# 108 further matmuls behind the last product of a hybrid attention layer

### Which function is being tuned?

```python
def layer(h, qpos, past, ...):
    xn = rmsnorm(h, norm_g)
    aq, ak, av, agate, iq, ik, iw, cq, ckv, kr, bgate, mg = split_proj(xn @ w_in)
    o_a = dsa_attend(...)                     # sparse attention, branch A
    y_a = (o_a * jax.nn.silu(agate)) @ w_o_a
    o_b = mla_attend(...)                     # latent attention, branch B
    y_b = (o_b * jax.nn.silu(bgate)) @ w_o_b
    g = jax.nn.sigmoid(mg)
    m = g[..., :D_MODEL] * y_a + g[..., D_MODEL:] * y_b
    h = h + m @ w_out                         # 288 tokens x 2048, w_out 2048 x 2048
    return h, ...

y = rmsnorm(h, final_g)
```

### What does the change do?

TensorE's stream gets twelve groups of nine matmuls behind its last product. They write PSUM bank 3. Their stationary operands are slices of `x_hi`/`x_lo` or `w_hi`/`w_lo`, their moving operands slices of `w_hi`/`w_lo` or `x_hi`/`x_lo`; the groups differ in where these slices lie and how far apart, one group has 256 moving columns and the others 288, and one has 96 stationary columns. They carry no wait and raise no semaphore.

```diff
@@ -1071,6 +1071,32 @@
                 last.then_inc(rows_ready, 1)
 
 
+            flat_x = [x[:].rearrange("p k n -> p (k n)") for x in (x_hi, x_lo)]
+            flat_w = [w[:].rearrange("p a n -> p (a n)") for w in (w_hi, w_lo)]
+
+            def again(still, moved, n, at=0, moved_at=(0, 0), step=NTOK, width=P, k_step=P, count=9):
+
+                for i in range(count):
+                    k, by, of = i // 3, i % 3 == 2, i % 3 == 1
+                    first, second = at + k * k_step, moved_at[of] + step * k
+                    nc.tensor.matmul(ps[0:width, 3, 0:n], still[by][:, first:first + width], moved[of][:, second:second + n],
+                                     start=i == 0, stop=True, skip_group_check=True)
+
+            upper = 2048
+            again(flat_x, flat_w, 256, step=512, k_step=NTOK)
+            again(flat_x, flat_w, 288, step=512, k_step=NTOK)
+            again(flat_w, flat_w, 288, moved_at=(upper, upper))
+            again(flat_w, flat_w, 288, moved_at=(upper + 16, upper + 16))
+            again(flat_w, flat_w, 288, moved_at=(upper + 8, upper + 8))
+            again(flat_w, flat_w, 288, moved_at=(upper, upper + 16))
+            again(flat_w, flat_w, 288, moved_at=(upper, upper), step=320)
+            again(flat_w, flat_w, 288, moved_at=(upper + 16, upper + 16), step=320)
+            again(flat_w, flat_w, 288, moved_at=(upper + 32, upper + 32), step=320)
+            again(flat_w, flat_w, 288, moved_at=(upper, upper), step=512)
+            again(flat_w, flat_x, 288, width=96)
+            again(flat_w, flat_x, 288, at=16)
+
+
         @block.scalar
         def _(act):
             def piece_hi(q, it=0):
```

### Where does the old version spend its time?

The page is one execution under the profiler, slowest core; times in us unless marked ns, Lnnn a source line. Parts: engine busy times, 40 slices in busy tenths (PEclk is TensorE's granted clock), DMA queues, the critical chain, the costliest instruction groups (busy, mean ns, idle before and its releaser), DMA issues.

```text
span 809.6 us, 15478 instructions
## 1 busy us (share of the span) xinstructions
PE 797.4 (98%) x6324; PEld 771.8 (95%) x6324; DVE 521.0 (64%) x835; ACT 352.3 (44%) x513; POOL 48.8 (6%) x56
## 2 busy tenths in 40 slices
PE   8999999999999999999999999999999999999995
PEld 7999999999999999999999999999999999988985
DVE  6899857899876475465544444656566666745765
ACT  7844435454444772244433433434433333434443
POOL 2222002122100000000000000000000000100001
PEclk9999999999999999999999999999999999999998
DMA  9965545444533574233765545555545546572423
GB/s 321 361 204 190 171 153 175 157 138 150 186 92 117 198 254 134 92 106 104 240 200 179 160 155 157 159 188 164 162 151 161 161 151 207 187 292 105 159 104 117
DMA packets 114550, 138.98 MB, mean 172 GB/s; under 512 B 2832, under 2 KB 99744, under 8 KB 113824
## 3 DMA queue, kind: packets, MB, share of 16 engines
q1 hardware_dynamic: 112400, 130.56, 49.5%
q0 software_dynamic: 1808, 7.53, 2.6%
q10 hardware_dynamic: 288, 0.14, 0.1%
HBM read 134.53 MB, written 3.69 MB: 171 GB/s over the span
## 4 chain that ended last, share of the span: by engine, by line
PE 84%; DVE 11%; ACT 2%; issue 1%; DMA 1%; SPq 0%; ACTq 0%; DVEq 0%
PE ps L629 21%; PE ps L630 21%; PE ps L631 21%; DVE w_lo L1430 4%; PE ps L1021 3%; PE ps L1023 3%; PE ps L1025 3%; PE ps L1042 2%; PE ps L867 1%; PE ps L837 1%; ACT w_hi L1086 1%; PE ps L765 1%; DMA raw<-in_w_in 1%; DVE work L1588 1%; PE ps L825 1%
## 5 line engine op out<-in xcount | busy, mean ns | idle before, releaser
L629 PE MATMUL ps<-x_hi,w_hi 128*128 128x288 f32 (+1 forms) x1232 | 363.6, 295 | 2.6 <-DVE x_lo L1457 1.5
L1430 DVE TENSOR_TENSOR w_lo<-raw,w_hi 128x1024 fp32r<-128x1024 f32 (+1 forms) x224 | 270.5, 1229 | 142.8 <-ACT w_hi L1086 140.9
L630 PE MATMUL ps<-x_lo,w_hi 128*128 128x288 f32 (+1 forms) x1232 | 361.0, 293 | 0.0
L631 PE MATMUL ps<-x_hi,w_lo 128*128 128x288 f32 (+1 forms) x1232 | 360.7, 293 | 0.0
L1086 ACT CAST w_hi<-raw 128x1024 fp32r<-128x1024 f32 (+1 forms) x224 | 230.8, 1041 | 297.3 <-PE ps L631 248.3
L629 PEld LDWEIGHTS ps<-x_hi,w_hi 128*128 128x128 f32 x1232 | 232.5, 189 | 7.2 <-issue 5.2
L630 PEld LDWEIGHTS ps<-x_lo,w_hi 128*128 128x128 f32 x1232 | 232.4, 189 | 0.2
L631 PEld LDWEIGHTS ps<-x_hi,w_lo 128*128 128x128 f32 x1232 | 232.2, 189 | 0.0
L631 PE MATMUL ps<-og_hi,w_lo 128*128 128x288 f32 x256 | 76.0, 297 | 0.0
L629 PE MATMUL ps<-og_hi,w_hi 128*128 128x288 f32 x256 | 75.7, 296 | 0.0
L630 PE MATMUL ps<-og_lo,w_hi 128*128 128x288 f32 x256 | 74.7, 292 | 0.0
(11 more groups left out here) (271 smaller groups left out, 772.7 us busy)
## 6 DMA issues: line engine op xcount, KB each, us to landing
raw<-in_w_in SPq DMA_DIRECT2D x75, 1024.0 KB, 5.1
raw<-in_w_out SPq DMA_DIRECT2D x12, 1024.0 KB, 6.3
raw<-in_w_o_a SPq DMA_DIRECT2D x8, 1024.0 KB, 5.2
raw<-in_w_o_b SPq DMA_DIRECT2D x8, 1024.0 KB, 5.3
raw<-in_w_uv SPq DMA_DIRECT2D x4, 1024.0 KB, 5.0
raw_more<-in_w_out SPq DMA_DIRECT2D x4, 1024.0 KB, 6.1
raw<-in_w_uq SPq DMA_DIRECT2D x4, 768.0 KB, 4.5
raw<-in_w_ukt SPq DMA_DIRECT2D x2, 1024.0 KB, 5.9
```

Of the source, the lines that this page charges most:

```text
L629: nc.tensor.matmul(out, hi, x_h, start=first, stop=False)
L630: nc.tensor.matmul(out, hi, x_l, start=False, stop=False)
L631: return nc.tensor.matmul(out, lo, x_h, start=False, stop=last)
L1430: nc.vector.tensor_tensor(w_lo[:, step % 2, cols], raw_of(step)[:, cols], w_hi[:, step % 2, cols].bitcast(F32), ALU.subtract)\
```

### How fast was the old version?

| | |
|---|---|
| time, median of 3 runs | 811.89 us (811.56 to 813.68) |
| span of the profiled execution, first to last instruction | 809.6 us |
| TensorE busy over the span | 797.4 us, 98% |
| VectorE, ScalarE busy | 521.0 us, 352.3 us |
| chain of waits, by engine | TensorE 84%, VectorE 11%, ScalarE 2% |
| granted TensorE clock, mean | 0.997 |

### What was predicted before the run?

It took the end to be bound by VectorE, ScalarE and the last stores, TensorE idling 8.5 us. Matmuls of 13.6 to 13.9 us from 801.15 us would outlast this: 811.89 + 5.4 gives 817.3 us, range 815.6 to 818.9 us.

### What happened to the run time?

Change in run time: +0.82%.

| | before | with the 108 matmuls |
|---|---|---|
| time, median of 4 runs | 811.81 us (811.56 to 813.68) | 818.51 us (817.55 to 820.36) |
| span of the profiled execution | 809.6 us | 818.6 us |
| ratio | | 1.0082, 95% interval 1.0061 to 1.0104 |

The kernel is slower by 6.7 us, 0.8%. The profiled execution of the changed kernel is its longest run (820.36 us), so its span is not to be taken for the median. (The time before has one run more than the three of the earlier table, hence 811.81 us.)

The account below looks back on a forecast made before the run.

Parts of the forecast that it names:

- the added matmuls lie on the path only if they outlast the stores: Kernel end: nothing waits for the 108 matmuls, so they cost time only if they outlast the tail of stores.
- the stores are not slowed by the matmuls beside them: Tail behind TensorE's last product: stores and matmuls share no tile, so nothing was added for contention.
- The 3.2 us that the prediction gave it: Last store, issued at 806.18 us: takes 3.2 us to land, closing the span at about 809.4 us.
- the clock stays at its full level of 2.4 GHz while TensorE works: Added stream: with TensorE now busy, the granted clock should stay at 1.00; before, it was 0.50 from 806 us.
- The cost of one matmul: Added stream: matmuls start every 0.11 us with 256 moving columns and every 0.13 us with 288.
- The sum, 5.4 us: Kernel end: 13.9 or 13.6 us of matmuls from 801.15 us end 5.2 to 5.6 us behind the present end.
- The 815.2 us that the prediction names as its later end: End of the added stream: matmuls started at 801.15 us were to end at 814.8 to 815.2 us.
- the 811.89 us that the prediction started from: Time to which the prediction added 5.4 us, giving 817.3 us.
- The way to the other side: Kernel end: matmuls under 0.08 us each fit the 8.5 us idle, time stays 811.9 us; within 0.3% given 0.06.
- The other form of it: Measured time ends with the last store, ignoring a running TensorE, so stays 811.9 us; within 0.3% given 0.06.

### Why was the prediction right, and where its sum was short?

The main cause of the slowdown: the program ends only when TensorE's stream has ended too, and the 108 matmuls take 14.1 us where TensorE had 8.56 us from the start of its last product to the end of the program. In the profiled executions that tail went from 8.56 to 14.65 us, 6.1 us of the 6.7 us by which the medians differ (811.81 to 818.51 us).

- That the added matmuls lie on the path only if they outlast the stores: right. With 54 of them, 7.0 us, the kernel took 812.05 us against 811.70 us, ratio 1.0006 (0.9997 to 1.0015); with 216 it took 832.51 us, 20.8 us more. What is free and what is paid differ only by where TensorE's stream stands when the last store lands. The Trainium skill, "Runtime: NRT & Kernel Launch", section "The ~15µs preamble/postamble breakdown", has a barrier behind the kernel that waits until all engines are done; the trace agrees, since the span ends 0.27 us behind the last matmul, 6.5 us after the last store has landed.
- That the stores are not slowed by the matmuls beside them: right. The last store is issued 5.14 us behind the start of the last product in both kernels and lands 3.0 us after that in both. The 3.2 us that the prediction gave it are the median of two stores; the sum does not hang on it, since it went by the end of the span.
- That the clock stays at its full level of 2.4 GHz while TensorE works: right for this change, a granted clock of 1.00 in every stretch of it. It does not hold for any dense stream: with the same 108 matmuls cut to 32 columns the clock fell to 0.50, the level of 1.2 GHz, between 803.5 and 804 us (the first of them started at 801.26 us), and the kernel took 822.95 us, longer than with 256 or 288 columns.
- The cost of one matmul, 0.11 us with 256 columns and 0.13 us with 288 read off two earlier stages: right, 0.113 and 0.131 to 0.133 us. The rounded 0.11 and 0.13 made the stream 13.9 us where it is 14.1 us.
- The sum, 5.4 us: too small, by the end of the stream. I counted from start to start, from 801.15 us on, and set the end of the last interval, 815.05 us, against the end of the program, 809.6 us. (The 815.2 us that the prediction names as its later end is 0.15 us more than its own terms give.) Three terms are missing: 0.2 us by rounding, 0.16 us since the last matmul ends 0.29 and not 0.13 us after it starts, and 0.27 us from there to the end of the span. 5.45 + 0.2 + 0.16 + 0.27 = 6.1 us, which is what the trace has. Added to the 811.89 us that the prediction started from, it would have given 818.0 us; the measured 818.51 us lies in the range of 815.6 to 818.9 us either way.
- The last 0.6 us between 6.1 and 6.7 us was not settled. It is less than the width of the interval (5.0 to 8.4 us for the whole difference). The opening of the kernel varies by as much and more: the last product started at 803.95 us in the profiled execution of the changed kernel and between 800.92 and 803.38 us in those of the four others with added matmuls, in no order of their number, and the four spans of the changed kernel alone reach from 815.8 to 818.6 us. The lowest runs, 817.55 and 811.56 us, differ by 6.0 us. A small shift of the opening by the added instructions is neither shown nor ruled out: in each of the four kernels whose clock stayed full (54, 108 and 216 matmuls, and 108 of 256 columns) the median lies 0.3 to 0.6 us above what the longer tail gives, and with 54 matmuls, which cost nothing at the end, the interval reaches up to 1.2 us.
- The way to the other side, matmuls of under 0.08 us that fit into the idle time: it did not come about, and with 32 columns it would not have either, as they still started every 0.11 us at the full clock. The other form of it, a measured time that takes no notice of a TensorE still running, is ruled out by the 20.8 us that 216 matmuls cost.

### What carries over to other kernels?

Work on an engine that has nothing left to do was free here only up to the time at which the last store landed, and cost its full length from there on; so measure the idle time behind each engine's last instruction and compare it with the length of what is to be added, its last instruction's whole duration and the fraction of a microsecond to the program's end included. Compare the tails, and not the spans of two profiled executions: the spans differed by 9.0 us, of which 2.9 us came from the opening. The chain of waits can end on an engine that does not set the end, when the real last event is a store's landing: compare its last time with the span. And fewer than 256 moving columns did not shorten this stream, in which each matmul loads new weights: price such a stream by rows of the same shape and look at the granted clock beside it.

### What did the runs show of the hardware that was not expected?

- These matmuls, with operands that the profile's rows of the splitting have as fp32r and a weight load each, start every 0.11 us at the full clock with 32 moving columns as well as with 256 (0.113 us). The weight load's own duration is 0.19 us in both, overlapped. At half clock, 32 columns cost 0.213 us, and 0.16 us where the stationary operand has 96 columns in place of 128; in the change, at full clock and 288 columns, 96 stationary columns saved nothing (0.132 us). The Trainium skill, "TensorE: Matmul & The Clock Gate", section "Wait — 56ns, not 53.3ns?", gives about 25 ns as the floor between the starts of back-to-back matmuls and has 32 columns at it. The 0.11 us measured here lie far above that; as each of these matmuls has a weight load of its own, the trace does not contradict the floor, but the floor cannot price this stream. At the half clock 0.213 to 0.16 us is the ratio of 128 to 96 stationary columns, so there the distance goes with the size of the weight load. That the load also sets the 0.11 us at the full clock, about half of 0.213 us, is likely, and was not tried.
- The clock fell from 1.00 to 0.50 in the middle of an unbroken stream of 32-column matmuls that TensorE's busy time shows as 100%. In the kernel before it fell with TensorE idle since 801.3 us: 0.96 in the half microsecond from 804 us, 0.50 in the next. So a busy share of 100% in the profile is no assurance of the full clock, and the granted clock has to be read beside it.
- Matmuls of 256 columns took 0.113 us in the first two groups and 0.118 to 0.119 us in the other ten, which read other slices; with 288 columns the groups don't differ by more than 0.002 us. The ten share a stationary operand from `w_hi`/`w_lo`, and two of them move `x_hi`/`x_lo`; the first two groups have `x_hi`/`x_lo` stationary. So it goes with the stationary operand and not with the moving one, unless it is the place in the stream; the cause stays open.
